# Four token-quarter differences per FFN move from VectorE to GpSimd in a seven-product FFN kernel

## The chip, the cores and the metric

The kernel runs on one core of a Trainium2 chip. The metric is the time of one execution on the device in microseconds (us), given as the median of several runs. The core has five engines that work side by side, each from an instruction queue of its own: TensorE (PE, matmuls), VectorE (DVE), ScalarE (ACT), GpSimd (POOL) and SyncE (SP, here the issuer of most DMAs). They are synchronised by semaphores.

## The reference

Two transformer blocks run one after the other on a sequence of 512 tokens of width 1024 in float32. The first has a gated linear attention mixer, the second a pooling and retention mixer. Between them and around them stand three feed-forward networks (FFNs) of the same kind, of hidden width 2816:

```python
def swiglu(h, w_in, w_out):                       # first block
    gate, up = jnp.split(h @ w_in, 2, axis=-1)
    return (jax.nn.silu(gate) * up) @ w_out
def swiglu_2(x, w1, w3, w2):                      # second block, twice
    return (jax.nn.silu(x @ w1) * (x @ w3)) @ w2
...
h = h + 0.5 * swiglu_2(rmsnorm(h, ffn1_norm[l]), ffn1_w1[l], ffn1_w3[l], ffn1_w2[l])
```

FFN 0 below is `swiglu`, FFN 1 and 2 are the two `swiglu_2`. The change concerns the products with the input weights (`w_in`, `w1`, `w3`) alone.

## The kernel before, in words

Activations lie with the 1024 channels on the partitions, as eight chunks of 128, and the 512 tokens along the free axis. A float32 product is made of three matmuls: each operand is split in an upper part, rounded by ScalarE (`hi`), and a lower part, the remainder by VectorE (`lo`), and hi·hi, hi·lo and lo·hi are summed.

The input weights of an FFN come in 11 pairs of column units (256 gate and 256 up columns). The first pair (`first_pair` on TensorE) is multiplied in the ordinary way. The other ten go by a form with seven products in place of eight: the input is cut in four quarters (two halves of the channels by two halves of the tokens), so are the weights of a unit, and seven products of sums and differences of quarters replace the eight of the plain form. For that VectorE makes seven token tiles once in each FFN, `xc[:, :, 0..6]`, each of 128 partitions and 4 x 256 columns. Four are the quarters themselves (two instructions at L2503 in FFN 0, eight at L2509 in FFN 1 and 2). The function `token_sums` (L2433 to L2439) makes the other values from them: x4 = x3 - x1, then x1 = x1 - x0 in place, x5 = x3 - x1, x6 = x2 - x5. Each waits for the one before it by the semaphore `x_made`.

From `xc`, ScalarE makes the upper parts (`token_hi`, L1632), each as soon as its `x_made` count is there, and VectorE the lower ones (`token_lo`, L2431). TensorE's `combined` (L1064) goes over the seven steps of `STEPS`, in the order of token tiles 0, 6, 5, 1, 4, 2, 3; in the first turn of an FFN each step waits for its `x_lo`, and for the weight part `combo_lo`.

The weights of each further unit pair go the same way in every turn: DMA into `w_pair`, sums and differences by VectorE (L2408 to L2425), upper parts by ScalarE (L1625), lower parts by VectorE (L2402). SyncE loads the next half of `w_pair` when the lower parts that read it are done.

VectorE's order at the start of an FFN is written out in its `ffn`: two weight lower parts, `tokens()` (the quarters, then `token_sums`), `token_lo(0)`, the scaled first gate in FFN 1 and 2, `token_lo(1)`, and then `first_combined()`.

GpSimd's queue is short: inverse roots (L484), the DMAs of the modulation weights, seven additions to `xT` ahead of FFN 0 (L522), sums of squares (L498, L500) and the pooling (L544 to L551).

Of the kernel before, what the change touches and what calls it, by code (L numbers as in the profile page):

```python
# [7 lines left out]
ALU = mybir.AluOpType  # L8
# [10 lines left out]
KD = D // P  # L19
# [111 lines left out]
def build(nc, a):  # L131
    with ExitStack() as ctx:
        sems = {}

        def sem(name):
            if name not in sems:
                sems[name] = ctx.enter_context(nc.semaphore(name))
            return sems[name]
# [4 lines left out]
        def place(name, shape, dtype=F32, at=None):  # L143
            size = int(np.prod(shape[1:])) * 4
            if at is None:
                at = top[0]
                top[0] += (size + 31) // 32 * 32
            assert at + size <= nc.sbuf_usable_end, (name, at, size)
            return nc.alloc_sbuf_tensor_at(name, shape, dtype, offset=at)
# [39 lines left out]
        xc = place("xc", [P, KD // 2, N_STEPS, TC], F32, big + 16 * KB)  # L189
# [130 lines left out]
        x_made, x_hi, x_lo = sem("token_combination_made"), sem("token_combination_hi_done"), sem("token_combination_lo_done")  # L320
# [156 lines left out]
        @block.gpsimd  # L477
        def _(pool):
            cnt = Counts(pool)
            pool.wait_ge(const_set, 3)  # L480

            def inverse_root(n, c0=0):
                pool.wait_ge(var_done, cnt.next(var_done))
                nc.gpsimd.tensor_tensor(root4[:, c0:c0 + n], col4[:, c0:c0 + n], power[:, 0:n], ALU.pow).then_inc(root_done, 1)  # L484

            def add_squares(j, chunks):

                for c in range(CPU):
                    if c == 0:
                        pool.wait_ge(chunk_done, cnt.next(chunk_done))  # L490
                    else:
                        pool.wait_ge(pair_out[j], cnt.next(pair_out[j]))

                    pool.wait_ge(sum_step, cnt.now(sum_step))
                    at = xT[:, chunks[c]]
                    if len(at.shape) == 3:
                        at = at.rearrange("p o t -> p (o t)")
                    nc.gpsimd.tensor_tensor(sq_pool[:], at, at, ALU.mult).then_inc(pool_step, 1)  # L498
                    pool.wait_ge(pool_step, cnt.next(pool_step))
                    nc.gpsimd.tensor_tensor(sq_sum[:], sq_sum[:], sq_pool[:], ALU.add).then_inc(sum_step, 1)  # L500
                    cnt.expect(sum_step)


            inverse_root(4)
            inverse_root(2)

            pool.wait_ge(norm_lo, KD)
            for q in range(MOD_PARTS):
                g, half = q // 2, q % 2
                if q >= 2:  # L510
                    pool.wait_ge(mod_used, q - 1)
                w = KD // 2 * P
                pool.dma_start(mod_raw[half][:].rearrange("p j k o -> p j (k o)"),
                               a["mod25"][4 * g:4 * g + 4, :, half * w:(half + 1) * w].rearrange("j p w -> p j w")).then_inc(mod_loaded[half], 16)
            for h in range(HG):
                inverse_root(PAIRS, PAIRS * h)
            inverse_root(4)

            inverse_root(PAIRS, PAIRS)
            for m in range(1, KD):  # L520
                pool.wait_ge(y_scaled, m + 1)
                nc.gpsimd.tensor_tensor(xT[:, m], xT[:, m], y_gla[:, m], ALU.add).then_inc(x_added, 1)  # L522
            inverse_root(PAIRS)
            inverse_root(PAIRS, 2 * PAIRS)

            cnt.expect(chunk_done, KD // 2)
            cnt.expect(sum_step, 2 * KD)
            for j in range(2):
                cnt.expect(pair_out[j], 4)
            with cnt.loop(2, {chunk_done: 2, pair_out[0]: 1, pair_out[1]: 1, sum_step: 4, pool_step: 4}) as i:  # L530
                for j in range(2):
                    add_squares(j, [bass.ds(i * 4 + (2 * j + c), 1) for c in range(CPU)])
            inverse_root(4)

            def pooling(g):


                w = WINDOWS[g]
                pool.wait_ge(u_copied, g + 1)
                u = cur = pool_u[g]  # L540
                s, turn = 1, 0
                while s < w:
                    nxt = tmp[2 + turn]
                    nc.gpsimd.tensor_copy(nxt[:, 0:s], cur[:, 0:s])  # L544
                    nc.gpsimd.tensor_tensor(nxt[:, s:T], cur[:, s:T], cur[:, 0:T - s], ALU.add).then_inc(pool_step, 1)
                    pool.wait_ge(pool_step, cnt.next(pool_step))
                    cur, s, turn = nxt, 2 * s, 1 - turn
                for x, y, op in ((cur[:, 0:16], pool_n[:, g, 0:16], ALU.mult), (cur[:], pool_n[:, g, 16:17].to_broadcast([P, T]), ALU.mult)):
                    nc.gpsimd.tensor_tensor(x, x, y, op).then_inc(pool_step, 1)
                    pool.wait_ge(pool_step, cnt.next(pool_step))  # L550
                nc.gpsimd.tensor_tensor(u[:], cur[:], u[:], ALU.subtract).then_inc(pooled, 1)  # L551
                pool.wait_ge(pooled, cnt.next(pooled))

            pool.wait_ge(mix_loaded, ONCE + 64)
            for g in range(4):
                pooling(g)

            inverse_root(HR * RCH)
            for n in range(4):
                add_squares(n % 2, (CPU * n, CPU * n + 1))  # L560
            inverse_root(4)

            inverse_root(2)
            inverse_root(2, 2)
# [1298 lines left out]
        def _(dve):  # L1863
            cnt = Counts(dve)
            V = nc.vector
# [566 lines left out]

            def token_sums(f):  # L2433

                for to, x, y in ((4, 3, 1), (1, 1, 0), (5, 3, 1), (6, 2, 5)):
                    dve.wait_ge(x_made, cnt.now(x_made))
                    V.tensor_tensor(xc[:, :, to], xc[:, :, x], xc[:, :, y], ALU.subtract).then_inc(x_made, 1)  # L2437
                    cnt.expect(x_made)
                dve.wait_ge(x_made, cnt.now(x_made))  # L2439

            def quarter_sum(f, n, c, half):
# [23 lines left out]
            def ffn(f, to_x, gains=None, last_ffn=False, next_gains=None):  # L2465
# [31 lines left out]
                def tokens():  # L2497

                    dve.wait_ge(norm_lo, cnt.now(norm_lo))
                    if not scaled:  # L2500
                        for part in range(2):
                            k = slice(KD // 2 * part, KD // 2 * (part + 1))
                            V.tensor_tensor(xc[:, :, 2 * part:2 * part + 2].rearrange("p k j t -> p k (j t)"),  # L2503
                                            af_hi[:, k].bitcast(F32), af_lo[:, k].bitcast(F32), ALU.add).then_inc(x_made, 1)
                            cnt.expect(x_made)
                    else:
                        for m in range(KD):
                            part, k = m // (KD // 2), m % (KD // 2)
                            V.scalar_tensor_tensor(xc[:, k, 2 * part:2 * part + 2].rearrange("p j t -> p (j t)"), xT[:, m], gains(m),  # L2509
                                                   roots[:], ALU.mult, ALU.mult).then_inc(x_made, 1)  # L2510
                            cnt.expect(x_made)
                    token_sums(f)
# [439 lines left out]
```

## Time and profile before

| what | value |
|---|---|
| median of 3 runs | 1669.88 us (1668.89 to 1673.77) |
| profiled execution | 1676.32 us, span 1674.5 us |
| mean granted clock of TensorE | 0.967 |
| TensorE busy | 1587.1 us |
| VectorE busy | 1119.9 us |
| ScalarE busy | 673.5 us |
| GpSimd busy | 117.9 us |

The span is the time from the first to the last instruction of the profiled execution. Busy times are sums over that span; an engine that is busy in a small share may still be the one that others wait for in a stretch. FFN 0 starts its seven-product part at about 357 us, FFN 1 at 746 us, FFN 2 at 1312 us.

### The profile page before, as it was taken

To read this page: it belongs to the slowest core of one execution; us is meant where nothing else is said; L and a number is where in the kernel's file an instruction comes from. 1 tells how busy PE (TensorE), PEld (TensorE's weight loads), DVE (VectorE), ACT (ScalarE), POOL (GpSimd) and SP (SyncE) were. 2 spreads that over 40 slices of the span, in tenths; PEclk is the share of its full clock that TensorE was granted. 3 is DMA by queue.
4 is the path that set the end of the run, shared out by engine and by line. 5 is a ranking of instruction groups with operands and counts; after the bars stand their busy time and mean duration, and the time that the engine had idled before them with its cause. 6 is when DMAs were issued, how large, how long until landed. Compare 5 with 4: busy or idle time off the path is not lost.

```text
span 1674.5 us, 23958 instructions
## 1 busy us (share of the span) xinstructions
PE 1587.1 (95%) x9945; PEld 1437.4 (86%) x9945; DVE 1119.9 (67%) x1345; ACT 673.5 (40%) x916; POOL 117.9 (7%) x106
## 2 busy tenths in 40 slices
PE   9999999987999999976999999999999779999998
PEld 7888888886999988866999988888887679999887
DVE  5898665787888653587888764247446778886533
ACT  4553465344444442434444442121322344444322
POOL 0100000110000000000000002153024000000000
PEclk9999999997999999988999999999999789999999
DMA  9534411112333232212333222332212023332332
GB/s 391 198 119 176 177 51 51 64 63 93 109 100 100 79 98 95 84 48 76 101 106 115 88 83 91 116 143 100 77 34 92 25 101 100 100 100 78 104 92 78
DMA packets 38346, 171.57 MB, mean 102 GB/s; under 512 B 3200, under 2 KB 5504, under 8 KB 32512
## 3 DMA queue, kind: packets, MB, share of 16 engines
q1 hardware_dynamic: 33920, 153.80, 27.1%
q0 software_dynamic: 4352, 16.78, 2.9%
q8 instruction: 47, 0.77, 0.2%
q14 instruction: 27, 0.22, 0.0%
HBM read 168.47 MB, written 2.10 MB: 102 GB/s over the span
## 4 chain that ended last, share of the span: by engine, by line
PE 77%; DVE 13%; DMA 4%; issue 3%; ACT 3%; POOL 0%; DVEq 0%; POOLq 0%; SPq 0%; ACTq 0%
PE bank L579 77%; DMA w_pair<-in_ffn_in 4%; DVE slot L2402 3%; ACT slot L1625 1%; DVE cbuf L2450 1%; DVE w_pair L2418 1%; DVE w_pair L2411 1%; DVE xc L2437 1%; DVE xc L2509 1%; DVE af_lo L2357 1%; ACT xc_hi L1632 0%; DVE w_pair L2425 0%; DVE h L2408 0%; DVE h L2457 0%; DVE qd L1944 0%
## 5 line engine op out<-in xcount | busy, mean ns | idle before, releaser
L579 PE MATMUL bank<-xc_hi,slot 128*128 128x256 f32 x3360 | 635.6, 290 | 72.5 <-ACT qd L1640 35.0
L579 PEld LDWEIGHTS bank<-xc_hi,slot 128*128 128x128 f32 x3360 | 545.5, 199 | 79.7 <-issue 41.3
L579 PE MATMUL bank<-xc_lo,slot 128*128 128x256 f32 x1680 | 485.9, 289 | 0.0
L579 PEld LDWEIGHTS bank<-xc_lo,slot 128*128 128x128 f32 x1680 | 333.8, 199 | 0.0
L1869 DVE TENSOR_TENSOR w_all<-w_raw,w_all 128x2048 fp32r<-128x2048 f32 (+2 forms) x80 | 155.0, 1938 | 241.2 <-ACT w_all L1332 241.0
L579 PE MATMUL bank<-g_rest,w_all 128*128 128x512 f32 (+1 forms) x988 | 304.4, 387 | 0.0
L1625 ACT ACTIVATE slot<-w_pair 128x1024 fp32r<-128x1024 f32 x180 | 186.7, 1053 | 291.0 <-DMA w_pair<-in_ffn_in 128.5
L2402 DVE TENSOR_TENSOR slot<-w_pair,slot 128x1024 fp32r<-128x1024 f32 x180 | 217.8, 1222 | 68.2 <-ACT slot L1625 68.1
L1332 ACT ACTIVATE w_all<-w_raw 128x2048 fp32r<-128x2048 f32 (+2 forms) x82 | 131.3, 1601 | 283.8 <-PE bank L579 283.8
L579 PEld LDWEIGHTS bank<-g_rest,w_all 128*128 128x128 f32 x988 | 185.3, 189 | 37.3
L579 PE MATMUL bank<-g_lo,w_all 128*128 128x512 f32 (+1 forms) x544 | 210.3, 386 | 0.0
L579 PEld LDWEIGHTS bank<-g_lo,w_all 128*128 128x128 f32 x544 | 102.8, 189 | 20.4
L579 PE MATMUL bank<-a_hi,w_all 128*128 128x512 f32 x384 | 119.5, 395 | 0.0
L579 PE MATMUL bank<-w_all,a_hi 128*128 128x512 f32 (+1 forms) x384 | 109.0, 359 | 0.0
L484 POOL TENSOR_TENSOR root<-col,power 128x4 f32<-128x4 f32 (+2 forms) x15 | 17.3, 1153 | 1039.3 <-DVE col L1896 849.2
L579 PEld LDWEIGHTS bank<-a_hi,w_all 128*128 128x128 f32 x384 | 71.3, 188 | 16.7 <-issue 2.3
L579 PE MATMUL bank<-w_all,a_lo 128*128 128x256 f32 (+1 forms) x256 | 78.8, 308 | 0.0
L579 PEld LDWEIGHTS bank<-w_all,a_hi 128*128 128x128 f32 x384 | 67.8, 189 | 10.3
L579 PE MATMUL bank<-a_lo,w_all 128*128 128x512 f32 x192 | 72.2, 389 | 0.0
L2411 DVE TENSOR_TENSOR w_pair<-w_pair 128x1024 f32<-128x1024 f32 x30 | 36.8, 1225 | 50.0 <-DMA w_pair<-in_ffn_in 49.8
L1645 ACT ACTIVATE cbuf<-cbuf 128x512 f32<-128x512 f32 x60 | 37.9, 632 | 50.4 <-DVE cbuf L2450 50.4
L579 PE MATMUL bank<-af_hi,w_all 128*128 128x512 f32 x186 | 55.3, 401 | 0.0
(325 smaller groups left out, 2076.8 us busy)
## 6 DMA issues: line engine op xcount, KB each, us to landing
w_pair<-in_ffn_in SPq DMA_DIRECT2D x60, 1024.0 KB, 5.2
w_raw<-in_ffn_out SPq DMA_DIRECT2D x24, 768.0 KB, 4.2
mod_raw<-in_mod POOLq DMA_DIRECT2D x16, 1024.0 KB, 5.5
w_raw<-in_ffn_out SPq DMA_DIRECT2D x24, 640.0 KB, 3.9
w_raw<-in_gla_in SPq DMA_DIRECT2D x10, 1024.0 KB, 5.2
w_raw<-in_mix_in SPq DMA_DIRECT2D x10, 1024.0 KB, 4.9
mod_w<-in_mod SPq DMA_DIRECT2D x8, 1024.0 KB, 19.0
w_raw<-in_ffn_in SPq DMA_DIRECT2D x6, 1024.0 KB, 4.8
```

The lines of the kernel that those rows point to most:

```text
L484: nc.gpsimd.tensor_tensor(root4[:, c0:c0 + n], col4[:, c0:c0 + n], power[:, 0:n], ALU.pow).then_inc(root_done, 1)
L579: return pe.matmul(out, lhs, rhs, start=first, stop=last, skip_group_check=True)
L1332: nc.scalar.activation(flat(w_hi[s])[:, 0:n], flat(w_raw[s])[:, 0:n], ACT.Copy).then_inc(hi_done[s], 1)
L1625: nc.scalar.activation(slot[j][:, 0], quarter(j, n), ACT.Copy).then_inc(combo_hi, 1)
L1645: nc.scalar.activation(cbuf[:, 0, c], cbuf[:, 0, c], ACT.Silu).then_inc(part_silu, 1)
L1869: V.tensor_tensor(flat(w_lo[s])[:, 0:n], flat(w_raw[s])[:, 0:n], flat(w_hi[s])[:, 0:n].bitcast(F32), ALU.subtract).then_inc(lo_done[s], 1)
L2357: V.scalar_tensor_tensor(lo[:, m], xT[:, m], gains(m), hi[:, m].bitcast(F32), ALU.mult, ALU.subtract).then_inc(norm_lo, 1)
L2402: V.tensor_tensor(slot[j][:, 1], quarter(j, n), slot[j][:, 0].bitcast(F32), ALU.subtract).then_inc(combo_lo, 1)
L2411: V.tensor_tensor(raw_quarter(0, 1), raw_quarter(0, 1), raw_quarter(1, 1), ALU.add).then_inc(early_sums, 1)
L2418: V.tensor_tensor(raw_quarter(1, 1), raw_quarter(1, 1), quarter(4, n), ALU.subtract).then_inc(late_sums, 1)
L2437: V.tensor_tensor(xc[:, :, to], xc[:, :, x], xc[:, :, y], ALU.subtract).then_inc(x_made, 1)
L2450: V.tensor_tensor(to, dec_k[which][:].rearrange("p (u t) -> p u t", u=CPU), bank[b][:].rearrange("p (u t) -> p u t", u=CPU), ALU.add).then ...
```

## The change

The four differences are issued on GpSimd. VectorE's `token_sums` only raises the count that it expects of `x_made` by four, and waits for it. GpSimd gets a function `token_sums(f)` with the same four subtractions in the same order, each waiting for the count of `x_made` that stands for the one before it; it is called in GpSimd's queue behind the additions to `xT` (FFN 0), behind the two inverse roots after them (FFN 1), and behind the inverse root of FFN 2's norm (FFN 2). The operands, the tile `xc` and all other instructions are as before.

```diff
+            def token_sums(f):
+
+                for j, (to, x, y) in enumerate(((4, 3, 1), (1, 1, 0), (5, 3, 1), (6, 2, 5))):
+                    pool.wait_ge(x_made, (0, 6, 18)[f] + (KD if f else 2) + j)
+                    nc.gpsimd.tensor_tensor(xc[:, :, to], xc[:, :, x], xc[:, :, y], ALU.subtract).then_inc(x_made, 1)
+
             inverse_root(4)
             inverse_root(2)
...
                 nc.gpsimd.tensor_tensor(xT[:, m], xT[:, m], y_gla[:, m], ALU.add).then_inc(x_added, 1)
+            token_sums(0)
             inverse_root(PAIRS)
             inverse_root(PAIRS, 2 * PAIRS)
+            token_sums(1)
...
             inverse_root(4)
+            token_sums(2)
...
             def token_sums(f):
 
-                for to, x, y in ((4, 3, 1), (1, 1, 0), (5, 3, 1), (6, 2, 5)):
-                    dve.wait_ge(x_made, cnt.now(x_made))
-                    V.tensor_tensor(xc[:, :, to], xc[:, :, x], xc[:, :, y], ALU.subtract).then_inc(x_made, 1)
-                    cnt.expect(x_made)
+                cnt.expect(x_made, 4)
                 dve.wait_ge(x_made, cnt.now(x_made))
```

## Rows read from the trace of the kernel before

**Rows 1.** The page: busy time by engine, and shares of the last chain.

```profile
PE 1587.1 (95%) x9945; PEld 1437.4 (86%) x9945; DVE 1119.9 (67%) x1345; ACT 673.5 (40%) x916; POOL 117.9 (7%) x106
...
PE 77%; DVE 13%; DMA 4%; issue 3%; ACT 3%; POOL 0%; DVEq 0%; POOLq 0%; SPq 0%; ACTq 0%
```

**Rows 2.** Grouping of tile xc: count, ns min/median/max, first and last start.

```profile
L2437 DVE TENSOR_TENSOR xc<-xc x12: 1224/1225/1226, 350.6 to 1308.4; 128x1024 f32<-128x1024 f32 x12
L2503 DVE TENSOR_TENSOR xc<-af_hi,af_lo x2: 2284/2284/2285, 346.1 to 348.3; 128x2048 f32<-128x2048 f32 x2
```

**Rows 3.** Chain of waits, FFN 0's start: start us, us, what.

```profile
350.60 1.24 DVE xc L2437
351.84 0.02 issue
...
354.38 1.24 DVE xc L2437
...
355.64 1.13 DVE xc_lo L2431
```

**Rows 4.** Timeline of TensorE: first product of each FFN, idle before in brackets.

```profile
356.97 0.55 PE L579 MATMUL bank<-xc_hi,slot 128*128 128x256 f32 x1 [3.79 <-issue]
...
745.64 0.55 PE L579 MATMUL bank<-xc_hi,slot 128*128 128x256 f32 x1 [9.61 <-DVE tmp L2482]
...
1312.39 0.55 PE L579 MATMUL bank<-xc_hi,slot 128*128 128x256 f32 x1 [6.79 <-DVE tmp L2482]
```

**Rows 5.** Window of FFN 1's differences: length, busy by engine, clock, DMA.

```profile
736.41:741.45 5.04, 0.00 (x0) 0.00 (x0) 4.90 (x5) 0.00 (x0) 0.00 (x0) 0.71 0.00 0
```

**Rows 6.** Timeline of GpSimd and VectorE around 340 and 1294 us.

```profile
340.00 1.29 POOL L522 TENSOR_TENSOR xT<-xT,y_gla 128x512 f32<-128x512 f32 x1 [0.62 <-DVE y_gla L2307]
...
1294.47 0.15 DVE L1896 TENSOR_SCALAR col<-bank 128x4 f32<-128x4 f32 x1
1294.70 1.02 POOL L484 TENSOR_TENSOR root<-col,power 128x4 f32<-128x4 f32 x1 [12.94 <-DVE col L1896]
1295.76 0.69 DVE L1899 TENSOR_TENSOR tmp<-ident,root 128x512 f32<-128x512 f32 x1 [1.14 <-POOL root L484]
```

**Rows 7.** Timeline of GpSimd, single operations between 1003 and 1133 us.

```profile
1003.15 1.04 POOL L498 TENSOR_TENSOR ke<-xT 128x512 f32 x1 [289.11 <-DVE xT L2387]
1004.27 1.29 POOL L500 TENSOR_TENSOR qd<-qd,ke 128x512 f32<-128x512 f32 x1
...
1115.04 1.03 POOL L545 TENSOR_TENSOR tmp<-pool_u 128x511 f32<-128x511 f32 x1
...
1117.56 1.28 POOL L551 TENSOR_TENSOR pool_u<-tmp,pool_u 128x512 f32<-128x512 f32 x1
...
1126.97 0.18 POOL L544 COPY tmp<-pool_u 128x1 f32<-128x1 f32 x1
...
1132.13 3.22 POOL L551 TENSOR_TENSOR pool_u<-tmp,pool_u 128x512 f32<-128x512 f32 x1
```

**Rows 8.** Timeline of VectorE beside two of these operations.

```profile
1005.57 0.69 DVE L2387 SCALAR_TENSOR_TENSOR xT<-bank,xT 128x512 f32<-128x512 f32 x1 [2.71 <-PE bank L579]
...
1131.77 2.43 DVE L1869 TENSOR_TENSOR w_all<-w_raw,w_all 128x2048 fp32r<-128x2048 f32 x1 [7.14 <-ACT w_all L1332]
```

**Rows 9.** Groups of two GpSimd lines: ns min/median/max, first and last start.

```profile
L549 POOL TENSOR_TENSOR tmp<-tmp,pool_n x8: 218/1040/2144, 1116.1 to 1141.7; 128x16 f32<-128x16 f32 x4, 128x512 f32<-128x512 f32 x4
L500 POOL TENSOR_TENSOR qd<-qd,ke x16: 1289/1617/3217, 1004.3 to 1280.1; 128x512 f32<-128x512 f32 x16
```

**Rows 10.** Windows of the same 74 matmuls in FFN 1 and FFN 0.

```profile
756.40:768.00 11.60, 11.54 (x74) 11.57 (x75) 8.48 (x10) 4.30 (x6) 0.00 (x0) 0.74 0.28 92
366.20:375.10 8.90, 8.89 (x74) 8.90 (x75) 7.03 (x8) 4.26 (x5) 0.00 (x0) 1.00 0.37 120
```

**Rows 11.** Window in the second turn of FFN 2.

```profile
1363.00:1367.00 4.00, 4.00 (x22) 4.00 (x21) 1.49 (x2) 0.00 (x0) 0.00 (x0) 0.55 0.76 263
```

## The prediction

> **What bounds the kernel now.** I read the page first: TensorE is busy in 95% of the span, VectorE in 67%, GpSimd in 7%, and the chain that ended last is 77% TensorE and 13% VectorE [rows 1]. From this average GpSimd looks free and VectorE does not set the pace. But the change sits at three places only, so I went to the grouping by tile for what is removed, then to the chain of waits and TensorE's timeline at those places.
>
> The grouping shows the removed work: 12 differences at L2437, 1.225 us each, four in each FFN. The first ones start at 350.6 us and the last one at 1308.4 us [rows 2]. The reader should see in the chain of FFN 0 that the four stand one behind the other, each 1.24 us with an issue gap of 0.02, from 350.60 to 355.64, and that the lower token part (L2431) and TensorE's first matmul come directly behind them [rows 3]. TensorE's timeline tells the same from the other side: before the first matmul of the seven products it sits idle 3.79 us in FFN 0, 9.61 us in FFN 1 and 6.79 us in FFN 2 [rows 4]. So at these three places the bound is VectorE: TensorE has finished the first column pair and waits for a line of VectorE work in which the four differences stand. A microsecond more between the quarters and L2431 is a microsecond more of idle TensorE, since in each case it waits already.
>
> **The change, part by part.**
>
> *Removed.* Four VectorE instructions in each FFN. In FFN 0 they take the 5.04 us from 350.60 to 355.64 [rows 3]; the window of FFN 1 has the same 5.04 with 4.90 us busy [rows 5], and FFN 2's differences have the same length [rows 2].
>
> *What stands in their place on VectorE.* `token_sums` now raises the expected count by four and then waits for it. In the trace VectorE starts its instructions in the order of its code, and all that follows (L2431, the scaled gate, the weight combinations from L2408 on) stands behind that wait. ScalarE's step 1 (combination 6) needs the last difference as well. So nothing of VectorE runs beside GpSimd's work: the engine changes, but the four differences stay in the same place of the same line. What counts is only whether GpSimd does four of them in less than 5.04 us.
>
> *When GpSimd can start.* Its wait is for both quarter sums of FFN 0 (or all eight products of FFN 1 and 2), as it was for VectorE. Ahead of it in its queue stand the seven additions of L522 in FFN 0, and the inverse root in FFN 1 and 2. The last of the additions in the trace starts at 340.00 and takes 1.29 us, ten before the quarters are made; the root of FFN 2 ends at 1295.7, nine before [rows 6]. Behind `token_sums` GpSimd has the next inverse roots and sums of squares, hundreds of microseconds away in FFN 0 and 1 and at the end of the kernel in FFN 2. The queue order costs nothing, in either direction.
>
> *Price of one difference on GpSimd.* The trace has no 128x1024 operation on this engine, so it is bounded by 128x512 ones. A sum or difference of two separate tiles took 1.29 us (L500 at 1004.27) or 1.28 us (L551 at 1117.56), and one whose two inputs are shifted views of the same 512 columns 1.03 us (L545) [rows 7]; beside the first of these VectorE was idle, up to 1005.57 [rows 8]. The part that doesn't grow is small: a copy of one column took 0.18 us [rows 7], and the shortest operation of L549, with 16 columns, 0.218 us [rows 9]. So from below: 0.218 plus 1008 columns at (1.03-0.22)/495 = 1.64 ns gives 1.87 us. From above, with no fixed part at all: 2 x 1.29 = 2.58 us. The quarters of a difference lie 1 to 3 KB apart, which is nearest to the two separate tiles of L500; with 0.18 us fixed that is 0.18 + 1023 x (1.29-0.18)/511 = 2.40 us. I take this. That the operands are four pieces of 256 columns with gaps, which no GpSimd row shows, is why I keep a dearer case below.
>
> The Trainium skill (GPSIMD Engine Reference, "Performance versus the Vector engine") gives 4497 ns for a two-input fp32 sum of 2048 columns on GpSimd and 2293 ns on VectorE, and its table of engine selection leaves such work to VectorE. By it a difference would be an estimated 2.25 us, and the sum below would be 3 x (4 x 2.25 + 0.36 - 5.04) = +13.0 instead of +14.8. The VectorE half agrees with this trace (2.284 us for 2048 columns at L2503, [rows 2]); the GpSimd half is a little under my 2.40.
>
> *Handing over.* From VectorE to GpSimd 0.08 us and back 0.04 us: the column of L1896 ends at 1294.62, the root starts at 1294.70 and ends at 1295.72, and VectorE starts at 1295.76 [rows 6]. Between two dependent GpSimd operations 0.08 us: 1003.15 + 1.04 = 1004.19, next start 1004.27 [rows 7]. That is 0.08 + 3 x 0.08 + 0.04 = 0.36 us in each FFN.
>
> *Sum.* Per FFN 4 x 2.40 + 0.36 = 9.96 us in place of 5.04, so +4.92; with three FFNs +14.8 us. With the lower bound 4 x 1.87 + 0.36 - 5.04 = 2.80, so +8.4; with the upper 4 x 2.58 + 0.36 - 5.04 = 5.64, so +16.9.
>
> *Where the delay goes.* Nothing I see gives it back. The next weights (w_pair) are loaded only when weight parts are done, which stand behind the wait on VectorE, so their transfers move along. The longer idle of TensorE has a second effect through the granted clock. The same 74 matmuls, those of the third step on, took 8.9 us at clock 1.00 in FFN 0 and 11.6 us at clock 0.74 in FFN 1 [rows 10]; FFN 2 has the pattern of FFN 1. Which of the two a later restart meets I can't read from the trace; this is worth 2.7 us either way in each FFN, and I take zero and keep it for the range.
>
> *Against which time.* The profiled execution took 1676.32 us (span 1674.5), 6.4 above the median of the three runs shown, 1669.88. The sum is a difference that doesn't rest on this: 1676.3 + 14.8 = 1691.1 for that execution, and 1669.9 + 14.8 = **1684.7 us** as the median.
>
> **The rivals.**
>
> *A cheap GpSimd difference.* If the quarters behave like L545's views, 1.87 us each: 1669.9 + 8.4 = 1678.3. For it: inputs and output lie in one tile. Against: L545's inputs lie a few columns apart, those here at least 256.
>
> *A dear one.* If the gaps in the operands cost, or GpSimd's typical mean under load holds, 2 x 1.62 = 3.24 us (median of L500, [rows 9]): 3 x (4 x 3.24 + 0.36 - 5.04) = +24.8, 1694.7. Against: of L500's 16 operations the one beside an idle VectorE is among the shortest, 1.29 us [rows 7, 8].
>
> *The two engines block each other.* The trace shows it: with VectorE in L1869 from 1131.77 for 2.43 us, L551 took 3.22 us at 1132.13 and not 1.28 [rows 7, 8], 1.94 more. If a two-input VectorE instruction ran beside each difference, 12 x 1.94 = 23.3 would be added to 14.8: 1708.0. It decides only if VectorE has something to issue between the quarters and L2431, and the wait leaves it nothing. The Trainium skill (SBUF — State Buffer, "Who interferes with whom") has this as a rule: a VectorE instruction with two SBUF inputs and a GpSimd one that reads SBUF lock each other out for a whole instruction. The trace agrees, by the 3.22 beside 1.28.
>
> *Not slower, by the clock.* TensorE's restart moves by 5 us against the falls of its clock. If the slow stretches after it went away, FFN 1 and 2 would gain 2.7 each [rows 10], and the second turn of each FFN, where the clock stands at 0.55 in four microseconds that TensorE is busy throughout [rows 11], 1.8 each, perhaps 3 with the stretches beside these: 5.4 + 3 x (1.8 to 3) = 10.8 to 14.4. The time comes within 0.3% (5 us) if at least 9.8 of this is won, so nearly all five stretches must change; then 1670 to 1674. Against: a longer idle stretch is ahead of each, and it is in an idle stretch that the clock fell: 0.71 in the window of FFN 1 in which TensorE did nothing [rows 5].
>
> **How the numbers follow.** My forecast (2.2 to 2.6 us a difference, clock about as before) gets 0.67, the cheap one 0.13, the dear one 0.10, the blocking 0.03, and not slower 0.07, of which 0.02 is faster: that needs all that the clock has to give together with a cheap difference, or a difference under (5.04-0.36)/4 = 1.17 us, less than L500 takes for half the columns. Cheap and dear are both slower by over 0.3%, which is about what a measurement of this kernel can tell from no change; only the cheap one with a good clock (8.4 - 5.4 = 3.0) would be within it, and is counted in the 0.07. So faster 0.02, same 0.05, slower 0.93. The range goes from the cheap case less one clock stretch (1678.3 - 2.7 = 1675.6, so 1676) to the upper bound plus two (1669.9 + 16.9 + 5.4 = 1692). This leaves out the dear case, the blocking and "not slower", 2 in 10.
>
> **What the profile after would show.** GpSimd has 12 new instructions on xc, of 2.4 us each, and about 29 us more busy time; VectorE 14.7 us less. VectorE's idle ahead of `token_lo` is put down to GpSimd, about 10 us at each of three places. TensorE's idle before the first product grows from 3.79, 9.61 and 6.79 to about 8.7, 14.5 and 11.7. Differences far from 2.4 us would make the size wrong; VectorE instructions inside those 10 us would make the mechanism wrong; and if TensorE's idle grows but the total doesn't, the delay was given back later, by the clock or by a wait that I did not see.

## The result and the profile after

The changed kernel took 1682.47 us (median of 3 runs, 1680.62 to 1683.83) against 1669.88: a ratio of 1.007, 95% interval 1.0051 to 1.009, so 8.5 to 15.0 us slower. Timed again over 5 rounds on one chip (first experiment) it was 1686.38 against 1673.93, ratio 1.0081 (1.0066 to 1.0095), 11 to 16 us. The forecast was +14.8 us. Differences in us below are such a ratio applied to the median of the kernel before; the medians by themselves differ from it by up to 1.3 us (12.6 us here and 12.5 in the repeat, where the ratios give 11.7 and 13.6), except in e7, where it is 1.6.

First the page's busy times, which answer to [rows 1], and the grouping of tile xc, to [rows 2]:

```profile
PE 1581.7 (94%) x9945; PEld 1432.9 (85%) x9945; DVE 1105.0 (66%) x1333; ACT 673.8 (40%) x916; POOL 146.1 (9%) x118
```

```profile
L508 POOL TENSOR_TENSOR xc<-xc x12: 2339/2340/2386, 350.5 to 1318.2; 128x1024 f32<-128x1024 f32 x12
```

VectorE lost 14.9 us of busy time and 12 instructions, GpSimd gained 28.2 us and 12. One difference takes 2.34 us on GpSimd where VectorE needed 1.225. The chain of waits of FFN 0, beside [rows 3] (start us, us, what):

```profile
350.45 0.07 issue
350.52 2.40 POOL xc L508
352.91 0.07 issue
352.98 2.35 POOL xc L508
...
357.82 2.35 POOL xc L508
360.17 0.02 issue
360.19 1.12 DVE xc_lo L2440
```

The same line as before, one difference behind the other, with another engine in it: 9.74 us from 350.45 to 360.19 in place of 5.04 from 350.60 (5.06 with the issue gap ahead of it). VectorE's timeline says the same in each FFN, with its idle time and what ended it in brackets:

```profile
360.19 2.36 DVE L2440 TENSOR_TENSOR xc_lo<-xc,xc_hi 128x1024 fp32r<-128x1024 f32 x2 [9.75 <-POOL xc L508]
...
749.93 1.23 DVE L2440 TENSOR_TENSOR xc_lo<-xc,xc_hi 128x1024 fp32r<-128x1024 f32 x1 [9.71 <-POOL xc L508]
...
1320.62 1.23 DVE L2440 TENSOR_TENSOR xc_lo<-xc,xc_hi 128x1024 fp32r<-128x1024 f32 x1 [9.72 <-POOL xc L508]
```

And TensorE's first product of each FFN, beside [rows 4]:

```profile
361.52 0.55 PE L588 MATMUL bank<-xc_hi,slot 128*128 128x256 f32 x1 [8.47 <-issue]
...
754.13 0.55 PE L588 MATMUL bank<-xc_hi,slot 128*128 128x256 f32 x1 [14.48 <-DVE tmp L2488]
...
1323.30 0.55 PE L588 MATMUL bank<-xc_hi,slot 128*128 128x256 f32 x1 [11.38 <-DVE tmp L2488]
```

Idle times of 3.79, 9.61 and 6.79 us have become 8.47, 14.48 and 11.38. Measured from the end of the quarters, the first product of an FFN is 4.68, 4.64 and 4.64 us later, 14.0 in all. The two profiled spans (1674.5 and 1682.0) differ by 7.5 only. The kernel before was profiled in an execution 6.4 us above its median, the changed one in one 1.4 above its own; a part of these 5 us lies in the same stretch of both kernels, from the third to the seventh step of an FFN's first turn. A step has 24 matmuls, and the 96 of this stretch are four steps; the seventh, ahead of which TensorE idles 3.8 us in every FFN, is the last of the turn. The expectations of e7 to e10 call this point "the second turn", which starts 4.1 to 5.3 us later, when the seventh step is done. The windows of the stretch (length, busy by engine, granted clock, DMA); before:

```profile
366.20:381.75 15.55, 11.75 (x96) 11.58 (x97) 11.91 (x14) 8.32 (x10) 0.00 (x0) 0.95 0.23 71
756.46:774.63 18.17, 14.38 (x96) 14.20 (x97) 13.30 (x16) 8.30 (x10) 0.00 (x0) 0.83 0.19 62
1323.20:1341.32 18.12, 14.32 (x97) 14.15 (x97) 13.31 (x16) 8.31 (x10) 0.00 (x0) 0.84 0.19 60
```

and after:

```profile
370.77:386.30 15.53, 11.74 (x96) 11.56 (x97) 11.90 (x14) 8.30 (x10) 0.00 (x0) 1.00 0.22 71
764.95:781.96 17.01, 13.22 (x97) 13.05 (x97) 13.30 (x16) 8.30 (x10) 0.00 (x0) 0.90 0.20 64
1334.12:1350.17 16.05, 11.96 (x97) 11.61 (x97) 13.22 (x16) 8.32 (x10) 0.00 (x0) 0.98 0.21 68
```

That is 3.3 us less, at a higher clock. Most of it lies in the third step, on which TensorE is busy throughout. In the kernel before it ran at the lower level of the clock in FFN 1 and at the upper one in FFN 0:

```profile
756.46:761.72 5.26, 5.26 (x24) 5.26 (x25) 5.19 (x8) 1.75 (x2) 0.00 (x0) 0.50 0.61 202
366.21:369.16 2.95, 2.95 (x24) 2.95 (x25) 2.95 (x5) 1.76 (x2) 0.00 (x0) 1.00 0.51 111
```

In the changed kernel the third step of FFN 1 took 4.43 us and that of FFN 2 3.39. When the second turn starts, the changed kernel is 3.9, 3.8 and 3.7 us behind in the three FFNs, 11.4 in all, of the 14.0 at the first product. Whether this give-back belongs to the change (theory 2, the clock gives part of the delay back) or to the pair of executions is the question of the first experiments.

### The profile page after: what moved, and what is told of

Same layout as the page of the kernel before. It is cut to its first block, busy times and chain, and to the rows that moved or that the text cites. A ratio compares the mean times of both kernels' runs of the same rounds, so it can differ in the third digit from the quotient of the medians.

```text
span 1682.0 us, 23958 instructions
## 1 busy us (share of the span) xinstructions
PE 1581.7 (94%) x9945; PEld 1432.9 (85%) x9945; DVE 1105.0 (66%) x1333; ACT 673.8 (40%) x916; POOL 146.1 (9%) x118
## 4 chain that ended last, share of the span: by engine, by line
PE 81%; DVE 9%; DMA 3%; ACT 2%; issue 2%; POOL 2%; DVEq 0%; POOLq 0%; SPq 0%; ACTq 0%
PE bank L588 81%; DMA w_pair<-in_ffn_in 2%; DVE slot L2411 2%; POOL xc L508 2%; ACT slot L1634 1%; DVE cbuf L2456 1%; DVE w_pair L2427 1%; DVE w_pair L2420 1%; DVE xc L2515 1%; DVE af_lo L2366 1%; DVE h L2417 0%; DVE w_pair L2434 0%; DVE xc_lo L2440 0%; ACT xc_hi L1641 0%; DVE qd L1953 0%
```

## The experiments

All ratios are to the kernel before on the same chip.

**e0, the changed kernel again.** No edit.

> The changed kernel itself, timed over more rounds. Theory 1 (the delay stands on the serial path and nothing gives it back): the profile after has 4.68, 4.66 and 4.66 us more between the quarters and the first lower token part, 14.0 in all, so 13 to 15 us over the kernel before. Theory 2 (TensorE's clock gives part of it back): the two profiled spans differ by 7.5 us only, so 7 to 11 us over it.

1686.38 us, 1.0081 (1.0066 to 1.0095), 13.6 us: in theory 1's range and above theory 2's, but the interval, 11.0 to 15.9 us, touches the upper edge of theory 2. Half of the delay given back is out; 1 to 3 us are not. In this run's profile the delay at the start of the second turn is 11.2 us, near the 11.4 of the first pair.

**e1, half of it.** VectorE makes the first two differences, GpSimd the last two.

```diff
-                for j, (to, x, y) in enumerate(((4, 3, 1), (1, 1, 0), (5, 3, 1), (6, 2, 5))):
+                for j, (to, x, y) in ((2, (5, 3, 1)), (3, (6, 2, 5))):
...
-                cnt.expect(x_made, 4)
+                for to, x, y in ((4, 3, 1), (1, 1, 0)):
+                    dve.wait_ge(x_made, cnt.now(x_made))
+                    V.tensor_tensor(xc[:, :, to], xc[:, :, x], xc[:, :, y], ALU.subtract).then_inc(x_made, 1)
+                    cnt.expect(x_made)
+                cnt.expect(x_made, 2)
                 dve.wait_ge(x_made, cnt.now(x_made))
```

> VectorE makes the first two differences and GpSimd the last two; VectorE still waits for all. Theory 1: the price is per difference, 2.42 us with its gap beside 1.26, so 2 x 1.16 + 0.07 = 2.4 us in each FFN and 7 us over the kernel before. Rival (the price is that of changing engines, whatever the count): still 11 us or more over it.

1678.76 us, 1.0034 (1.0022 to 1.0046), 5.7 us. The price goes with the number of differences, not with the change of engine.

**e2, one difference twice.** GpSimd makes x4 = x3 - x1 a second time.

```diff
-                    nc.gpsimd.tensor_tensor(xc[:, :, to], xc[:, :, x], xc[:, :, y], ALU.subtract).then_inc(x_made, 1)
+                    nc.gpsimd.tensor_tensor(xc[:, :, to], xc[:, :, x], xc[:, :, y], ALU.subtract).then_inc(x_made if j else pool_step, 1)
+                    if j == 0:
+                        pool.wait_ge(pool_step, cnt.next(pool_step))
+                        nc.gpsimd.tensor_tensor(xc[:, :, to], xc[:, :, x], xc[:, :, y], ALU.subtract).then_inc(x_made, 1)
```

> GpSimd makes the first difference twice, with the same values; all else as in the changed kernel. Theory 1: 2.42 us more in each FFN, 7.3 us over the changed kernel, about 20 over the kernel before. Theory 2 (the delay is partly given back later by clock or waits): at most half of it arrives, under 4 us over the changed kernel.

1694.52 us, 1.0127 (1.0112 to 1.0143), 21.3 us, 7.7 more than e0 (8.1 by the medians). VectorE's wait in FFN 0 has grown from 9.75 by one difference:

```profile
361.80 2.36 DVE L2443 TENSOR_TENSOR xc_lo<-xc,xc_hi 128x1024 fp32r<-128x1024 f32 x2 [12.17 <-POOL xc L508]
```

So with two, four and five differences on GpSimd (a doubled one adds its whole 2.42 us, a moved one 1.16), the added work in the chain is 7.0, 14.0 and 21.3 us and the time grew by 5.7, 13.6 and 21.3, each within about 2.5 us. A delay at this place arrives whole, or nearly so: the intervals leave room for 1 to 3 us given back.

**e3, a shorter wait.** VectorE goes on after two of the four.

```diff
                 cnt.expect(x_made, 4)
-                dve.wait_ge(x_made, cnt.now(x_made))
+                dve.wait_ge(x_made, cnt.now(x_made, 2))
```

> As the changed kernel, but VectorE goes on after two of GpSimd's four differences: the first lower token part, and in FFN 1 and 2 the scaled gate, run beside the other two. Theory 1 (it is VectorE's wait for all four that puts their length on the path): the second lower token part can start 10.8 us after the quarters, where the profile after has 10.9, 15.3 and 13.8, so 0, 4.5 and 3 us less, 7.5 in all: 5 to 7 us over the kernel before. Rival (two-input VectorE instructions and GpSimd's differences shut each other out): the difference beside the lower part grows from 2.34 to about 3.5 us, and 1 to 2 us of that gain are lost in each FFN: 8 to 11 us over the kernel before.

1685.99 us, 1.0073 (1.006 to 1.0086), 12.2 us (10.0 to 14.4): no gain clear of the intervals; it is a miss of theory 1, and a little worse than the rival had it. The chain of FFN 0 shows the rival's mechanism: the third difference, which has VectorE's lower part beside it, takes 3.42 us.

```profile
352.38 2.35 POOL xc L508
354.73 0.07 issue
354.80 3.42 POOL xc L508
358.22 0.07 issue
358.29 2.40 POOL xc L508
```

From the quarters to the third step it took 21.4, 21.6 and 21.3 us in the three FFNs, where the changed kernel had 20.3, 24.7 and 23.2: 1.1 lost, 3.1 and 1.9 won. But then the stretch to the seventh step was longer, above all in FFN 0, where TensorE had started early, run out of work ahead of the second and third steps (2.50 and 3.45 us idle) and met a lower clock (18.02 us at 0.84 in place of 15.53 at 1.00). In FFN 0:

```profile
371.23:389.25 18.02, 14.22 (x96) 14.05 (x97) 11.91 (x14) 8.31 (x10) 0.00 (x0) 0.84 0.19 61
```

With 16.89 us in FFN 1 and 17.50 in FFN 2 it is 52.4 us in the three, where the changed kernel has 48.6: the 3.9 won are gone at the seventh step of this profile. At the start of the second turn it is 1.2 us ahead of the changed kernel.

**e4, work for VectorE beside GpSimd.** As e3, and the three weight sums (3.75 us) are moved ahead of the wait.

```diff
...
+                    if f == 1:
+                        dve.wait_ge(ahead_hi, 2 * len(AHEAD) + 1)
+                    weight_first_two(f, 1)
+                    weight_second(f, 1)
                     token_sums(f)
...
-                    weight_first_two(f, 1)
-                    weight_second(f, 1)
                     for j in (2, 3):
```

> As the run that waits for two differences, and VectorE makes the three weight sums and differences of the first turn (3.75 us) ahead of that wait, beside GpSimd's first two. Theory A (the engines work side by side): GpSimd's differences stay at 2.34 us and the 3.75 us leave VectorE's path in each FFN: 11 us under the run that waits for two, so 3 to 6 us under the kernel before. Theory B (they shut each other out for whole instructions): four two-input VectorE instructions of 1.22 us stand between or beside GpSimd's four, the chain to the last difference grows by 3.5 to 5 us, which uses up the 3.75: 5 to 10 us over the kernel before.

1675.09 us, 1.0026 (1.0015 to 1.0036), 4.3 us over the kernel before: far from theory A, at the lower edge of B. VectorE's timeline in FFN 0, and then GpSimd's:

```profile
350.76 1.22 DVE L2417 TENSOR_TENSOR h<-w_pair 128x1024 f32<-128x1024 f32 x1
352.01 3.27 DVE L2420 TENSOR_TENSOR w_pair<-w_pair 128x1024 f32<-128x1024 f32 x1
355.32 3.25 DVE L2427 TENSOR_TENSOR w_pair<-w_pair,h 128x1024 f32<-128x1024 f32 x1
358.49 3.35 DVE L2440 TENSOR_TENSOR xc_lo<-xc,xc_hi 128x1024 fp32r<-128x1024 f32 x1
```

```profile
350.92 3.28 POOL L508 TENSOR_TENSOR xc<-xc 128x1024 f32<-128x1024 f32 x1 [9.35 <-DVE xc L2509]
...
357.56 3.20 POOL L508 TENSOR_TENSOR xc<-xc 128x1024 f32<-128x1024 f32 x1
360.84 3.24 POOL L508 TENSOR_TENSOR xc<-xc 128x1024 f32<-128x1024 f32 x1
```

All but VectorE's first instruction of 1.22 us have become 3.3, and those of 2.34 us 3.2. Four instructions of each engine took 13.2 us together; the eight alone would be 4 x (2.34 + 1.22) = 14.2 one behind the other, and 9.7 if they ran side by side. Here the two engines took nearly the time that they would have taken in turn.

**e5, the control.** VectorE makes all four; only the order of its work is new.

`token_sums` makes the first two on VectorE, and `late_sums_of` the other two:

```diff
-                for j, (to, x, y) in enumerate(((4, 3, 1), (1, 1, 0), (5, 3, 1), (6, 2, 5))):
+                for j, (to, x, y) in ():
...
+            def late_sums_of(f):
+
+                for to, x, y in ((5, 3, 1), (6, 2, 5)):
...
                 def first_combined():
 
-                    weight_first_two(f, 1)
-                    weight_second(f, 1)
...
                 if scaled:
                     first_gate()
+                late_sums_of(f)
+                weight_first_two(f, 1)
+                weight_second(f, 1)
                 token_lo(f, 1)
```

> Control: VectorE makes all four differences as in the kernel before, but in another order: two of them, the first lower token part, the scaled gate, the other two, the three weight sums, the second lower token part. Nothing of it on GpSimd. By either theory only the waits of VectorE for ScalarE are filled (1.64 us each in FFN 1 and 2, near 0 in FFN 0) and TensorE starts 2.5 us sooner: 1 to 4 us under the kernel before.

1662.55 us, 0.9948 (0.9934 to 0.9963), 8.7 us faster than the kernel before; the sign was right, the size underrated by half or more. From the quarters to TensorE's seventh step it took 31.0, 33.1 and 32.2 us, where the kernel before had 31.2, 38.3 and 36.7: nearly all of the gain is in FFN 1 and 2. In FFN 1 VectorE has no idle time any more at its second lower part, where it had 1.64 us before (the first line is of the kernel before, the others of e5):

```profile
747.02 1.23 DVE L2431 TENSOR_TENSOR xc_lo<-xc,xc_hi 128x1024 fp32r<-128x1024 f32 x1 [1.64 <-ACT xc_hi L1632]
...
746.60 1.23 DVE L2427 TENSOR_TENSOR w_pair<-w_pair,h 128x1024 f32<-128x1024 f32 x1
747.74 1.22 DVE L2440 TENSOR_TENSOR xc_lo<-xc,xc_hi 128x1024 fp32r<-128x1024 f32 x1
748.94 1.23 DVE L2411 TENSOR_TENSOR slot<-w_pair,slot 128x1024 fp32r<-128x1024 f32 x1
```

TensorE starts 2.5 us sooner, and the stretch that took 18.2 us at clock 0.83 lies in a window of 1.00 (here from the second step on):

```profile
749.06:768.42 19.36, 15.06 (x120) 14.54 (x121) 16.52 (x18) 11.63 (x14) 0.00 (x0) 1.00 0.18 56
```

Of the 5.1 us of FFN 1 at the seventh step, 3.0 are there at the start of the third, where TensorE waits for the other engines, and 2.1 lie in the stretch behind it (16.04 us in place of 18.17). How far the second follows from the first, no run tells apart.

**e6, the split.** The order of e5, with the last two differences on GpSimd.

> The order of the control, with the last two differences on GpSimd, beside VectorE's first lower token part, scaled gate and weight sums. Theory A (side by side): two differences of VectorE, 2.5 us, leave its path in each FFN, 7.5 us under the control, so 8 to 11 us under the kernel before. Theory B (they shut each other out): 2 x 2.34 us of GpSimd and four VectorE instructions of 1.22 us stand one behind the other, 2 us more than the control in FFN 0 and about equal where the gate reads PSUM: from 2 us under to 4 us over the kernel before, with GpSimd's differences at 3.5 us or VectorE's sums at more than 1.22.

1664.14 us, 0.996 (0.9946 to 0.9973): faster than the kernel before, but not than e5. It is 6.7 us (4.5 to 9.0) under the kernel before. Both theories missed that, since both were reckoned from a control that came out better than expected; against the control, where A said 7.5 us less, it is about 2 us more with overlapping intervals. In FFN 0 the seventh step starts 2.0 us later after the quarters than in e5 (33.0 and 31.0), as B had it, with GpSimd's two at 6.71 us together and VectorE's sums stretched:

```profile
351.45 3.42 DVE L2417 TENSOR_TENSOR h<-w_pair 128x1024 f32<-128x1024 f32 x1
354.90 3.25 DVE L2420 TENSOR_TENSOR w_pair<-w_pair 128x1024 f32<-128x1024 f32 x1
358.18 1.23 DVE L2427 TENSOR_TENSOR w_pair<-w_pair,h 128x1024 f32<-128x1024 f32 x1
```

**e7 and e8, TensorE kept busy, too long.** Matmuls of ones in TensorE's idle time, in the changed kernel (e7) and in the control (e8).

```diff
+            fills = [{0: (6, 62), 2: (6, 28)}, {0: (5, 108), 2: (5, 40)}, {0: (6, 82), 2: (6, 40)}]
...
                     for n, (x, b, begins) in enumerate(STEPS):
+                        keep_busy(*fill.get(n, (6, 0)))
...
-                combined(True)
+                combined(True, fills.pop(0))
```

> The changed kernel, and TensorE fills its idle time ahead of the first and the third step of each FFN's first turn with matmuls of ones into a bank that nobody reads (62, 108, 82 and 28, 40, 40 of them). Theory 2 (what the delay brings beyond its own length, or gives back, is TensorE's granted clock): the clock stays at 1.00, the stretch from the third step to the second turn takes 15.5 us in each FFN, where the changed kernel has 15.5, 17.0 and 16.1 and the kernel before 15.6, 18.2 and 18.1; 2 to 4 us under the changed kernel, 9 to 11 over the kernel before. Rival (the clock plays no part, the chain through VectorE and ScalarE sets the stretch): within 1 us of the changed kernel.

> The control order (all on VectorE), with the idle time of TensorE ahead of the first and the second step filled in the same way (10, 60, 30 and 32, 30, 30). If the clock is what the control still loses, its stretches from the second step to the second turn, 19.9, 19.4 and 19.9 us, all go to 18 to 18.5 us: 3 to 5 us under the control, 11 to 14 us under the kernel before. If not, it is within 1 us of the control.

1715.78 us, 1.0256 (1.024 to 1.0273), and 1680.5 us, 1.0043 (1.0027 to 1.006). Their times say nothing of the clock: I had counted one such product as half of what it takes, and the fill of FFN 0 ran for 14 us in a gap of 8.5. The profile of e7 does: its stretch from the third to the seventh step took 15.5 us in each FFN, as theory 2 had it, so its length goes with the clock.

```profile
351.49 14.01 PE L588 MATMUL bank<-ones 128*128 128x128 f32 x124
```

**e9 and e10, fills that fit.** As e7 and e8 with fewer products; e9, and then e10:

```diff
+            fills = [{0: (6, 34), 2: (6, 15)}, {0: (5, 60), 2: (5, 21)}, {0: (6, 46), 2: (6, 21)}]
...
+            fills = [{0: (6, 5), 1: (6, 18)}, {0: (5, 33), 1: (5, 17)}, {0: (6, 16), 1: (6, 17)}]
```

> The changed kernel with TensorE's idle time filled again, with numbers that fit: one such product of ones takes 0.226 us (14.01 us for 62 in the run before), so 34, 60 and 46 ahead of the first step (7.7, 13.6, 10.4 us of idle times of 8.5, 14.5, 11.4) and 15, 21, 21 ahead of the third. Theory 2 (clock): the stretch from the third step to the second turn takes 15.5 us in each FFN, where the changed kernel has 15.5, 17.0 and 16.1: 1 to 4 us under the changed kernel, 9 to 12 over the kernel before. Rival: the clock plays no part, within 1 us of the changed kernel.

> The control order (all on VectorE) with fills that fit: 5, 33, 16 ahead of the first step and 18, 17, 17 ahead of the second. If the clock is what the control still loses there, its stretches from the second step to the second turn, 19.9, 19.4 and 19.9 us, go to 18 to 18.5 us: 3 to 5 us under the control, 11 to 14 us under the kernel before. If not, within 1 us of the control.

e9: 1686.87 us, 1.0081 (1.0066 to 1.0096), the same ratio as e0. e10: 1666.36 us, 0.9955 (0.994 to 0.997), that of e5 within both intervals. The fill of e9 left TensorE 1.71 us of idle time in FFN 0 in place of 8.5, and the mean clock of the execution rose from 0.967 to 0.982:

```profile
358.52 0.36 PE L588 MATMUL bank<-xc_hi,slot 128*128 128x256 f32 x1 [1.71 <-issue]
```

```profile
core 0: 1684.9 us, clock 0.982
```

From the quarters to the third step e9 took 20.4, 24.8 and 23.3 us and e0 20.3, 24.7 and 23.2. The first step ran in 2.9 us in place of 4.8 to 5.3, and the third began no sooner: ahead of it TensorE waits for the other engines, in FFN 1 of e0 for 2.92 us, ended by ScalarE:

```profile
765.18 0.36 PE L588 MATMUL bank<-xc_hi,slot 128*128 128x256 f32 x1 [2.92 <-ACT qd L1649]
```

From the third to the seventh step e9 took 15.5, 16.0 and 16.0 us, where e0 took 15.6, 17.0 and 17.0:

```profile
764.03:780.07 16.04, 11.98 (x96) 11.63 (x97) 13.20 (x16) 8.31 (x10) 0.00 (x0) 1.00 0.23 70
```

So the clock counts in this stretch, by 2.0 us in all. But the seventh step then ran at a lower clock in two FFNs (FFN 0 and 2) and took the 2.0 us back. In FFN 2 of e0 and of e9:

```profile
1351.25:1355.39 4.14, 4.14 (x25) 4.14 (x26) 2.23 (x3) 0.06 (x1) 0.00 (x0) 0.67 0.73 249
1351.78:1357.04 5.26, 5.26 (x24) 5.26 (x25) 2.41 (x4) 1.06 (x1) 0.00 (x0) 0.50 0.54 195
```

At the start of the second turn e9 stands at 130.9 us in the three FFNs together, e0 at 130.8, the profile after at 131.0 and the kernel before at 119.6. A clock held up over the longer gap does not make the changed kernel faster. The time is the rival's, and theory 2 as e0 put it, 7 to 11 us, keeps only the edge of the intervals of e0 and e9. Whether the 2.6 us that the first pair of profiles shows given back by the second turn belong to the change or to the executions profiled stays open: the kernel before has one profile, and by itself varied by 5.7 us over 11 runs.

## Why the prediction was right, and where not

*The place.* "What counts is only whether GpSimd does four of them in less than 5.04 us." So it was: VectorE idle for 9.75, 9.71 and 9.72 us (about 10 predicted), TensorE for 8.47, 14.48 and 11.38 (8.7, 14.5, 11.7), and e1 and e2 show that the delay scales with the work put there.

*The price.* 2.34 us a difference, predicted 2.40, from a fixed part of 0.18 and the slope of the 1.29 us rows [rows 7]. The gaps in the operands cost nothing visible, so the dear case is out, and the cheap one (1.87) too. Handing over took 4 x 0.07 + 0.02 = 0.30, predicted 0.36. With these the sum is 3 x (4 x 2.34 + 0.30 - 5.04) = 13.9 in place of 14.8. The Trainium skill's price (GPSIMD Engine Reference, "Performance versus the Vector engine"), by which it would be an estimated 2.25 us, was about as close from the other side: 13.0.

*No give-back.* Right in the main, with an open end. The timings (11.7 us, 8.5 to 15.0, and 13.6 us, 11.0 to 15.9) fit the whole 14.0 and also the 11.4 that the profiles leave at the second turn. The zero was a choice for which the prediction had no row ("Which of the two a later restart meets I can't read from the trace"), so that the sum lies within both intervals is in part luck.

*The clock.* Of the clock the prediction said "this is worth 2.7 us either way in each FFN". The rows [rows 10] are the same 74 matmuls with TensorE busy in 11.54 of 11.60 and 8.89 of 8.90 us, at two clocks, and the size holds. The difference lies in the third step and the one behind it, and the same stretch took between 15.5 us at a clock of 1.00 and 18.2 at 0.83 in these traces. What the prediction lacked is what comes behind that stretch: in e9 the 2.0 us won there were lost again in the seventh step. The rival "not slower" needed at least 9.8 us from the clock; the two profiles of the changed kernel show 2.6 and 2.8 by the second turn.

*The two engines blocking each other.* Rightly held off by the wait, which leaves VectorE nothing to issue: all twelve differences stayed at 2.34 to 2.39 us. The mechanism itself is there as soon as VectorE has work (e3, e4, e6). The Trainium skill (SBUF — State Buffer, "Who interferes with whom") has two such instructions contend for a shared port pair under an exclusive lock; e4 agrees but for a tenth: a pair took about 3.3 us, where one behind the other would be 2.34 + 1.22 = 3.56.

*Unasked in the prediction* was whether the wait for all four was the fault. Not by itself: with the wait cut to two (e3) nothing clear of the intervals was won, and with work moved beside GpSimd (e4) about 9 us of the changed kernel's loss were won back, but it was still slower than the kernel before. A similar reordering without GpSimd (e5) is the fastest kernel of this study, with e6 and e10 within its interval.

## What to carry to other kernels

Before moving work to an idle engine, ask whether the engine that gives it up has something else to do, and something that doesn't meet the moved work: here VectorE waited 9.7 us for what it had done itself in 5.0. In e4 the two-input elementwise work of GpSimd and VectorE in SBUF shared time rather than adding speed, so look first for idle time and for order on VectorE's own queue; that gave 0.5%. And when a delay is a hundredth of the span, compare distances inside the profiles, not the spans of two single executions, and at more than one point: 14.0 us at the first product were 11.4 at the second turn.

## What the runs showed of the hardware

Beside each other, both engines' instructions get longer, not just the one that comes second: VectorE's from 1.22 to 3.3 us and GpSimd's from 2.34 to 3.2 (e4), so a VectorE instruction can show 2.7 times its length with nothing wrong in it but its neighbour. And a step of 24 matmuls on which TensorE is busy throughout took 5.26 us at a granted clock of 0.50 (1.2 GHz) and 2.95 at 1.00 (2.4 GHz). Even so, the mean granted clock of the execution rose from 0.967 to 0.982 in e9 with no effect on the time: up to the third step TensorE then only waited longer for the other engines, and the 2.0 us won behind it were lost in the seventh step, at a clock of 0.51, 0.62 and 0.50 where e0 had 0.63, 0.61 and 0.67.
